# Attention values of four steps in one group instead of two, two steps to a PSUM bank, six buffers of transposed weights

## The chip, the cores and the metric

The program runs on one core of a Trainium2 chip. Five engines work side by side, each through its own queue in order: TensorE (PE in the rows; PEld is its loading of stationary operands), VectorE (DVE), ScalarE (ACT), GpSimd (POOL) and SyncE (SP), which issues most DMAs. They wait for each other by semaphores. The metric is the device time of one launch in microseconds; lower is better.

## What is computed

Three transformer-like blocks run one after the other on 256 tokens of width 1024, in fp32 with residual additions. The parts that the change touches are three attentions with softmax, each over 256 positions in two blocks of 128 queries:

```python
# block 0: window attention (8 heads, "A") and latent attention (8 heads, "B"), both from one projection
out_a = swa_sink_attention(a_q, a_k, a_v, sinks)
out_b = mla_attention(q_nope, q_rope, k_nope, k_rope, v)
h = h + concatenate([out_a, out_b]) @ w_out
# block 1: attention with decay, 16 heads ("C0" the first eight, "C1" the last eight)
s = einsum('bqhd,bkhd->bhqk', q_b, k) * scale + c_b - c_keys
out = einsum('bhqk,bkhd->bqhd', softmax(where(kpos <= qpos, s, -inf)), v) @ w_out
# block 2: attention of 8 heads ("M") beside a gated branch
y_a = moba_attention(q, k, v) @ moba_w_proj
```

Before and after them stand large products with weights (feed-forward layers, projections, an expert layer), which make up most of the time.

## The kernel before

The weights are streamed from HBM in units of 128 x 2048 numbers. Each is split on ACT into a rounded part (w_hi) and on DVE into the rest (w_lo), and a product on PE is three matmuls: high with high, high with low, low with high (lines 321, 322 and 325). Every program below is one list of instructions per engine, in an order written out by hand; nothing is scheduled later.

The class `Attention` handles one set of eight heads as eight **steps**: step r takes two heads of one block of 128 queries. Steps 0 to 3 are the first block, with 128 keys; steps 4 to 7 the second, with 256. In step s of its loop the engines do this:

- PE: scores of step s (line 981, and 986 for the mask of A and B), transposes of the weights of step s - 2 (L328), and **values** (L1016): weights times v, written into 128 columns of PSUM bank 4 (even steps) or 5 (odd steps), two heads in the upper and lower 64 partitions.
- ACT: the copy of finished values into the high part of the output (L1032), the copy of transposed weights from PSUM into one of four buffers (L1038, `ext`), the exponential of step s (L1046).
- DVE: the maximum of step s (L1070), inverse sum and scaling of step s - 1 (L1085, L1095), and last the subtraction that makes the low part of the values (L1103). Its signal is called `o_lo`.

`values_at` says which values belong to which step: at every odd s two steps, s - 5 and s - 4. So values of steps (0, 1) come at s = 5, (2, 3) at 7, (4, 5) at 9, (6, 7) at 11. In M the last two go alone: (4, 5) and 6 at s = 9, 7 at s = 10. Values of step r wait for the subtraction of step r - 2, because they use the same bank.

A and B run in one chain of 21 steps, B eight steps behind A (so step 13 of the chain is step 5 of B); C0 and C1 likewise. From chain step 9 (A) or 10 (C0) on, one product of the output projection (`tensor_begin`, three matmuls that read a_both) is put behind each step; it waits for the `o_lo` of one step of A or C0. In chain steps 16, 17 and 18 a product on the values of B or C1 stands at the head of the step (`tensor_begun_rest`, reading x_both), which waits for `o_lo` of step 0, 1, 2 of B or C1; the rest follows behind step 20. In the chain of C, ACT splits a weight unit behind chain step 18, and DVE makes its low part behind chain step 19, ahead of the subtractions of step 20. M runs alone, with a whole weight unit of matmuls behind each of its steps up to 8, and then `out_part`, the products of its output.

Of the kernel before, what the change touches and what calls it, by code (L numbers as in the profile page):

```python
# [16 lines left out]
P = 128  # L17
# [128 lines left out]
def build(nc, a, stop=None):  # L146
    with ExitStack() as ctx:
        def sb(name, cols, dt=F32):
            return ctx.enter_context(nc.sbuf_tensor(name, [P] + list(cols), dt))
# [35 lines left out]
        f_hi, f_lo = f_both[:, :, 0, :], f_both[:, :, 1, :]  # L185
        stat = sb("stat", [5, 2 * HEADS_C])
        arena = sb("arena", [17408])
        banks = ctx.enter_context(nc.psum_tensor("banks", [P, 8, BLK], F32))
# [15 lines left out]
        def view(at, *dims):  # L204
            return shaped(arena[:, at:at + int(np.prod(dims))], *dims)
# [717 lines left out]
        alibi_bf = one_j.bitcast(BF16).rearrange("p (h k) -> p h k", h=HEADS_A)  # L923

        class Attention:
            def __init__(self, key, heads, keys, q, k, v, out, sc, ex, bias=None, sink=None, wide=False, prev=None,
                         diagonal=False, base=0, masks=None, more=None, paired=8):
                self.key, self.heads, self.keys, self.q, self.k, self.v, self.out = key, heads, keys, q, k, v, out
                self.sc, self.ex, self.bias, self.sink, self.wide, self.prev = sc, ex, bias, sink, wide, prev
                self.diagonal, self.base, self.masks, self.paired = diagonal, base, masks, paired  # L930
                self.ext = [mid[:, i, :] for i in range(2)] + ([more[:, i, :] for i in range(2)] if more is not None else [])
                self.steps = [(n, h0) for n in range(NT) for h0 in range(0, heads, 2)]
                self.n_steps = len(self.steps) + (4 if self.wide or paired < len(self.steps) else 5)

# [29 lines left out]
            def tensor_step(self, pe, s):  # L964
                if self.at(s):
                    self.tensor_scores(pe, s)
                if self.at(s - 2):
                    self.tensor_weights(pe, s - 2)
                for r in self.values_at(s):
                    self.tensor_values(pe, r)  # L970

# [49 lines left out]
            def scalar_step(self, act, s):  # L1021
                for r in self.values_at(s - 1):
                    self.scalar_out(act, r)
# [29 lines left out]
            def vector_step(self, dve, s):  # L1053
# [36 lines left out]
                if self.at(s - 1):  # L1090
# [5 lines left out]
                    last.then_inc(*dve_done.mark("scaled", key, r))  # L1096
                for r in self.values_at(s - 1):
                    self.vector_out(dve, r)

# [33 lines left out]
        def up_to(n):  # L1133
# [13 lines left out]
        att_a = Attention("A", HEADS_A, up_to, lambda hd, n: qt_a[:, hd, n * P:(n + 1) * P], lambda hd: kt_a[:, 0, :],  # L1147
                          lambda hd, t: v_a[:, t, hd // 4, :], a_at(), None, ex_e, None, sinks, more=ext_e,
                          masks=lambda n, hd: alibi_bf[:, hd, (P if n == 0 else 0):T])
        att_b = Attention("B", HEADS_B, up_to, lambda hd, n: qt_b[0:WB, hd, n * P:(n + 1) * P], lambda hd: kt_b[0:WB, hd, :],  # L1150
                          lambda hd, t: v_b[:, t, hd, :], x_at(4), None, ex_e, prev="A", base=8, more=ext_e,
                          masks=lambda n, hd: causal_bf)

# [229 lines left out]
        def attend_c(half):  # L1383
            h0 = 8 * half
            return Attention(f"C{half}", 8, up_to, lambda hd, n: qt_c[0:WC, h0 + hd, n * P:(n + 1) * P],
                             lambda hd: kt_c[0:WC, h0 + hd, :], lambda hd, t: values_c[:, t, h0 + hd, :],
                             (a_at(), x_at(4))[half], None, ex_c, prev="C0" if half else None,
                             diagonal=True, base=8 * half, more=view(6272, 2, BLK))

# [205 lines left out]
        def pool_odd(pool):  # L1595
# [16 lines left out]
        att_m = Attention("M", HEADS_M, up_to, lambda hd, n: qt_m[:, hd, n * P:(n + 1) * P], lambda hd: kt_m[:, hd // 2, :],  # L1612
                          lambda hd, t: values_m[:, t, hd, :], a_at(), None, ex_m, diagonal=True, more=view(3072, 2, BLK), paired=6)
        PAIRS_M = ((4, 5), (6, 7), (4, 5), (6, 7), (6, 7), (4, 5), (6, 7), (6, 7), (6, 7))
# [1381 lines left out]
```

## Time and profile before

| | us |
|---|---|
| median of 3 runs | 2036.39 |
| lowest, highest run | 2036.25, 2036.99 |
| span of the profiled execution, first to last instruction | 2034.3 |
| matmul busy time on PE | 2021.4 (99%) |
| DVE busy | 1545.4 (76%) |
| ACT busy | 1076.5 (53%) |

No time of the profiled execution as a whole is given beside its span; the span lies 2.1 us under the median of the runs. The chain A and B stands between 227 and 270 us of the span, C0 and C1 between 716 and 789, M between 1064 and 1130. A row of the timeline gives the start, how long a group of like instructions took, the engine, the line, what is written and read, and the count; in brackets the idle time before it and what ended it. Ends of matmuls are modelled and overlap the next one; where PE's time goes is read from the starts. A matmul in fp32 shows as two records, so values of two steps with 128 keys are x8 in a row, and with 256 keys x16.

### The profile page before, as it was taken

The numbers are of one execution on the slowest core, as the hardware profiler recorded it, in microseconds if no ns is written. First come the engines' busy times: TensorE is split into PE (matmuls) and PEld (weight loads), VectorE is DVE, ScalarE is ACT, GpSimd is POOL, SyncE is SP. The second block draws the span as 40 slices with busy tenths as digits, with TensorE's granted clock in tenths as the row PEclk, the third lists the DMA queues.
The fourth block names the chain that finished last, engine by engine and source line by source line (L and its number), as shares of the span: only waits on it lengthen the run. The fifth ranks groups of instructions, "written<-read, shape, count | busy, mean of one in ns | idle before, by whom it ended". The sixth has DMA issues, their size and how long they took to land.

```text
span 2034.3 us, 26355 instructions
## 1 busy us (share of the span) xinstructions
PE 2021.4 (99%) x10387; PEld 1698.9 (84%) x10387; DVE 1545.4 (76%) x2466; ACT 1076.5 (53%) x1332; POOL 23.3 (1%) x38
## 2 busy tenths in 40 slices
PE   9999999999999999999999999999999999999998
PEld 7888788888888887888888888888888888888887
DVE  7886778876977566887676756999989857677675
ACT  6445664446444556444557556556566654444443
POOL 0000000000000000000000000000000000000000
PEclk9999999999999999999999999999999999999999
DMA  7654345554555442555554535466799998777773
GB/s 266 226 197 168 137 163 192 201 189 168 206 189 204 149 162 110 202 191 189 189 207 148 184 126 206 161 234 230 236 293 287 298 333 319 305 303 280 281 287 114
DMA packets 97033, 433.76 MB, mean 213 GB/s; under 512 B 7728, under 2 KB 41152, under 8 KB 52496
## 3 DMA queue, kind: packets, MB, share of 16 engines
q1 hardware_dynamic: 95584, 426.51, 59.0%
q0 software_dynamic: 1328, 5.58, 0.8%
q8 instruction: 83, 1.36, 0.3%
q14 instruction: 38, 0.31, 0.0%
HBM read 397.46 MB, written 34.60 MB: 212 GB/s over the span
## 4 chain that ended last, share of the span: by engine, by line
PE 96%; DVE 2%; ACT 1%; issue 0%; DMA 0%; SPq 0%; POOLq 0%; POOL 0%; DVEq 0%; ACTq 0%
PE banks L321 23%; PE banks L325 23%; PE banks L322 23%; PE banks L2177 13%; PE banks L2180 7%; PE banks L328 3%; PE banks L2400 1%; PE banks L981 1%; PE banks L1016 1%; DVE w_lo L281 1%; DVE arena L662 0%; PE banks L507 0%; PE banks L2240 0%; DMA raw<-in_w 0%; PE banks L406 0%
## 5 line engine op out<-in xcount | busy, mean ns | idle before, releaser
L281 DVE TENSOR_TENSOR w_lo<-raw,w_hi 128x2048 fp32r<-128x2048 f32 x334 | 763.9, 2290 | 269.7 <-ACT w_hi L276 268.0
L276 ACT ACTIVATE w_hi<-raw 128x2048 fp32r<-128x2048 f32 x335 | 640.4, 1914 | 471.6 <-PE banks L325 457.0
L321 PE MATMUL banks<-w_hi,x_both 128*128 128x512 f32 (+2 forms) x1488 | 581.0, 390 | 0.4 <-DVE mid L743 0.2
L325 PE MATMUL banks<-w_hi,x_both 128*128 128x512 f32 (+2 forms) x1488 | 577.0, 388 | 0.0
L322 PE MATMUL banks<-w_lo,x_both 128*128 128x512 f32 (+2 forms) x1488 | 576.8, 388 | 0.0
L321 PEld LDWEIGHTS banks<-w_hi,x_both 128*128 128x128 f32 x1488 | 279.3, 188 | 58.1 <-issue 1.1
L325 PEld LDWEIGHTS banks<-w_hi,x_both 128*128 128x128 f32 x1488 | 279.3, 188 | 56.9
L322 PEld LDWEIGHTS banks<-w_lo,x_both 128*128 128x128 f32 x1488 | 279.5, 188 | 54.8
L321 PE MATMUL banks<-w_hi,a_both 128*128 128x512 f32 x608 | 239.8, 394 | 0.3 <-DVE a_both L1103 0.2
L325 PE MATMUL banks<-w_hi,a_both 128*128 128x512 f32 x608 | 236.8, 390 | 0.0
L322 PE MATMUL banks<-w_lo,a_both 128*128 128x512 f32 x608 | 236.8, 389 | 0.0
L2177 PE MATMUL banks<-x_both,w_hi 128*128 128x512 f32 x640 | 203.7, 400 | 0.0
L662 DVE STREAM_TRANSPOSE arena<-mid 32x128 f32<-32x128 f32 x640 | 193.5, 302 | 9.1
L2177 PE MATMUL banks<-a_both,w_hi 128*128 128x512 f32 x512 | 160.8, 395 | 0.0
L2180 PEld LDWEIGHTS banks<-x_both,w_lo 128*128 128x128 f32 x640 | 120.2, 188 | 28.4
L321 PEld LDWEIGHTS banks<-w_hi,a_both 128*128 128x128 f32 x608 | 114.1, 188 | 25.1 <-issue 1.5
L325 PEld LDWEIGHTS banks<-w_hi,a_both 128*128 128x128 f32 x608 | 114.1, 188 | 24.2
L322 PEld LDWEIGHTS banks<-w_lo,a_both 128*128 128x128 f32 x608 | 114.2, 188 | 22.6
L2180 PE MATMUL banks<-x_both,w_lo 128*128 128x256 f32 x640 | 126.0, 278 | 0.0
L2180 PEld LDWEIGHTS banks<-a_both,w_lo 128*128 128x128 f32 x512 | 96.2, 188 | 22.7
L2180 PE MATMUL banks<-a_both,w_lo 128*128 128x256 f32 x512 | 100.6, 278 | 0.0
L2177 PEld LDWEIGHTS banks<-x_both,w_hi 128*128 128x128 f32 x640 | 97.4, 189 | 0.1
(238 smaller groups left out, 1669.7 us busy)
## 6 DMA issues: line engine op xcount, KB each, us to landing
raw<-in_w SPq DMA_DIRECT2D x337, 1024.0 KB, 4.8
parked_t<-arena SPq DMA_DIRECT2D x32, 512.0 KB, 9.6
arena<-parked_t SPq DMA_DIRECT2D x8, 2048.0 KB, 10.5
arena<-parked_a SPq DMA_DIRECT2D x32, 512.0 KB, 5.9
parked_a<-one_i SPq DMA_DIRECT2D x21, 512.0 KB, 7.6
parked_a<-mid SPq DMA_DIRECT2D x11, 512.0 KB, 8.1
raw<-in_w SPq DMA_DIRECT2D x12, 256.0 KB, 7.1
one_i<-in_alibi POOLq DMA_DIRECT2D x1, 1024.0 KB, 6.1
```

Of the source, the lines that this page charges most:

```text
L276: act.activation(w_hi[:, u % RING, :, :], raw[:, u % RING, :, :], ACT.Copy).then_inc(*act_done.mark("w_hi", u))
L281: e.tensor_tensor(w_lo[:, u % RING, :, :], raw[:, u % RING, :, :], f32(w_hi[:, u % RING, :, :]), ALU.subtract).then_inc(*dve_done.mark("w_ ...
L321: pe.matmul(out, hi, w_hi[:, s, b, 0:width], start=start, stop=False)
L322: pe.matmul(out, hi, w_lo[:, s, b, 0:width], start=False, stop=False)
L325: return pe.matmul(out, lo, w_hi[:, s, b, 0:width], start=False, stop=stop)
L328: return pe.transpose(out, src, ident[0:src.shape[0], 0:src.shape[0]])
L662: last = dve.transpose(dst[:, :, :, q, :], src[:, :, :, o, :])
L981: last = pe.matmul(bank[b][:, j * nk:(j + 1) * nk], self.q(h0 + j, n), self.k(h0 + j)[:, k0:k0 + nk], start=True, stop=not self.masks)
L1016: last = pe.matmul(out, self.v(rh + j, tiles[i]), self.ext_at(r)[:, (j * len(tiles) + i) * P:(j * len(tiles) + i + 1) * P], start=i == 0, ...
L2177: pe.matmul(out[:, :], w_hi[:, s, b, at:at + P], source(k).rearrange("p s t -> p (s t)"), start=k == 0, stop=False)
L2180: last = pe.matmul(out[:, 0:T], w_lo[:, s, b, at:at + P], source(k)[:, 0, :], start=False, stop=k == KC - 1)
L2400: last = pe.matmul(bank[banks[j // 4]][:, j % 4 * P:(j % 4 + 1) * P], hot_i[:, slot, j // 2, :, j % 2], hot_j[:, slot, 1 + k, j // 2, :, j ...
```

## The change

A table per attention now says which values come at which step: `BY_FOUR` for A and C0, `LAST_BY_TWO` for B and C1, `LAST_ALONE` for M. A group of four steps writes two banks, two steps beside each other in each bank, signals once at its end, and is read by one copy on ACT and one subtraction on DVE per bank (128 x 256 where two steps share the bank). A group waits for the subtractions of the group before it. Six buffers of transposed weights stand in place of four (`ext_more` is new). The wide attention of the third block (X) keeps the old functions.

```diff
+        BY_FOUR = {7: (0, 1, 2, 3), 11: (4, 5, 6, 7)}
+        LAST_BY_TWO = {7: (0, 1, 2, 3), 9: (4, 5), 11: (6, 7)}
+        LAST_ALONE = {7: (0, 1, 2, 3), 9: (4, 5, 6), 10: (7,)}
...
-                self.ext = [mid[:, i, :] for i in range(2)] + ([more[:, i, :] for i in range(2)] if more is not None else [])
+                self.ext = [mid[:, i, :] for i in range(2)]
+                if more is not None:
+                    self.ext += [more[:, i, :] for i in range(2)] + [ext_more[:, i, :] for i in range(2)]
...
             def values_at(self, s):
 
-                out = [s - 5, s - 4] if s % 2 and self.at(s - 4) and s - 4 < self.paired else []
-                return out + ([s - 3] if self.at(s - 3) and s - 3 >= self.paired else [])
+                return self.groups.get(s, ())
...
+            def group_before(self, group):
+
+                if group[0]:
+                    return dve_done["o_lo", self.key, group[0] - 1]
+                return dve_done["o_lo", self.prev, 7] if self.prev else None
...
+            def tensor_group(self, pe, group):
+                key = self.key
+                before = self.group_before(group)
+                if before:
+                    pe.wait_ge(*before)
+                for r in group:
+                    rn, rh = self.steps[r]
+                    tiles, at = self.keys(rn), r // 2 % 2 * P
+                    pe.wait_ge(*act_done["weights", key, r])
+                    for i in range(len(tiles)):
+                        for j in range(2):
+                            last = pe.matmul(bank[4 + r % 2][j * 64:(j + 1) * 64, at:at + P], self.v(rh + j, tiles[i]),
...
+                last.then_inc(*pe_done.mark("values", key, group[-1]))
+
+            def scalar_group(self, act, group):
+                act.wait_ge(*pe_done["values", self.key, group[-1]])
+                for members, hi, _, psum in self.group_outs(group):
+                    act.activation(hi, psum, ACT.Copy).then_inc(*act_done.mark("o_hi", self.key, members[-1]))
+
+            def vector_group(self, dve, group):
+                for members, hi, lo, psum in self.group_outs(group):
+                    dve.wait_ge(*act_done["o_hi", self.key, members[-1]])
+                    dve.tensor_tensor(lo, psum, f32(hi), ALU.subtract).then_inc(*dve_done.mark("o_lo", self.key, members[0]))
+                for r in group:
+                    dve_done.also("o_lo", self.key, r)
```

The last two lines give every step of a group the count of the group's last subtraction: whoever waits for `o_lo` of step 0 waits for both banks.

First place, PE in chain steps 15 and 16 of A and B. In the order before (old line numbers), from the transposes of B's step 5 to the product that waits for `o_lo` of B's step 0 (the last row):

```order
L328 MATMUL banks<-consts_sb,arena 128x128 [waits dve_done,act_done]
L328 MATMUL banks<-consts_sb,arena 128x128 x3
L1016 MATMUL banks<-arena 64x128 [waits act_done,dve_done]
L1016 MATMUL banks<-arena 64x128
L1016 MATMUL banks<-arena 64x128 [waits act_done,dve_done]
L1016 MATMUL banks<-arena 64x128
L321 MATMUL banks<-w_hi,a_both 128x512 [waits dve_done]
L322 MATMUL banks<-w_lo,a_both 128x512
L325 MATMUL banks<-w_hi,a_both 128x512
L321 MATMUL banks<-w_hi,x_both 128x512 [waits dve_done,act_done]
```

The same place after (L989 is the values, L322 the first matmul of a product):

```order
L329 MATMUL banks<-consts_sb,arena 128x128 x3
L989 MATMUL banks<-arena 64x128 [waits act_done,dve_done]
L989 MATMUL banks<-arena 64x128
L989 MATMUL banks<-arena 64x128 [waits act_done]
L989 MATMUL banks<-arena 64x128
L989 MATMUL banks<-ext_more,arena 64x128 [waits act_done]
L989 MATMUL banks<-ext_more,arena 64x128
L989 MATMUL banks<-ext_more,arena 64x128 [waits act_done]
L989 MATMUL banks<-ext_more,arena 64x128
L322 MATMUL banks<-w_hi,a_both 128x512 [waits dve_done]
L323 MATMUL banks<-w_lo,a_both 128x512
L326 MATMUL banks<-w_hi,a_both 128x512
```

Behind it comes the same product on x_both. The values of steps 0 and 1 of B have moved down from chain step 13 to 15; one product on a_both now lies between them and the product that reads their result.

Second place, DVE from chain step 14 to the end of the chain, before (L1070 maximum, L1085 inverse, L1095 scaling, L1103 subtraction):

```order
L1095 TENSOR_SCALAR arena<-arena,stat 128x256
L1103 TENSOR_TENSOR x_both<-banks,x_both 128x128 [waits act_done] x2
L1070 TENSOR_REDUCE stat<-banks 128x2 [waits pe_done]
L1085 RECIPROCAL stat<-stat 128x2 [waits act_done]
L1095 TENSOR_SCALAR arena<-arena,stat 128x256 [waits dve_done]
L1095 TENSOR_SCALAR arena<-arena,stat 128x256
L1085 RECIPROCAL stat<-stat 128x2 [waits act_done]
L1095 TENSOR_SCALAR arena<-arena,stat 128x256 [waits dve_done]
L1095 TENSOR_SCALAR arena<-arena,stat 128x256
L1103 TENSOR_TENSOR x_both<-banks,x_both 128x128 [waits act_done] x6
```

And after (L1122, L1137, L1147 and L1002 are the same four):

```order
L1147 TENSOR_SCALAR arena<-arena,stat 128x256
L1122 TENSOR_REDUCE stat<-banks 128x2 [waits pe_done]
L1137 RECIPROCAL stat<-stat 128x2 [waits act_done]
L1147 TENSOR_SCALAR arena<-arena,stat 128x256 [waits dve_done]
L1147 TENSOR_SCALAR arena<-arena,stat 128x256
L1137 RECIPROCAL stat<-stat 128x2 [waits act_done]
L1147 TENSOR_SCALAR arena<-arena,stat 128x256 [waits dve_done]
L1147 TENSOR_SCALAR arena<-arena,stat 128x256
L1002 TENSOR_TENSOR x_both<-banks,x_both 128x2x128 [waits act_done] x2
L1002 TENSOR_TENSOR x_both<-banks,x_both 128x128 [waits act_done] x4
```

The subtractions of steps 0 and 1 of B stood behind the scaling of step 14; now they are one with those of steps 2 and 3, behind the scaling of B's step 7.

## Rows read from the trace of the kernel before

**Rows 1.** Page, part 1: busy time, share of span and instructions by engine.

```profile
PE 2021.4 (99%) x10387; PEld 1698.9 (84%) x10387; DVE 1545.4 (76%) x2466; ACT 1076.5 (53%) x1332; POOL 23.3 (1%) x38
```

**Rows 2.** Busy time by stretch; PEclk is the granted clock, 1.00 is 2.4 GHz.

```profile
core 0: us, PE busy (x) PEld busy (x) DVE busy (x) ACT busy (x) POOL busy (x), PEclk, DMA share, GB/s
226.00:246.00 20.00, 18.30 (x142) 14.34 (x142) 18.48 (x75) 14.93 (x62) 0.00 (x0) 1.00 0.25 98
...
240.49:248.05 7.56, 6.62 (x63) 5.37 (x62) 7.46 (x26) 6.38 (x23) 0.00 (x0) 1.00 0.00 0
755.27:764.35 9.08, 8.87 (x81) 7.43 (x80) 8.79 (x27) 7.24 (x24) 0.00 (x0) 1.00 0.27 110
```

**Rows 3.** Timeline of PE, chain steps 14 and 15 of A and B.

```profile
256.70 0.60 PE L981 MATMUL banks<-arena 96*128 96x256 f32 x2
...
258.88 0.60 PE L981 MATMUL banks<-arena 96*128 96x256 f32 x2
...
260.45 0.66 PE L1016 MATMUL banks<-arena 128*64 128x128 f32 x8
261.04 0.50 PE L321 MATMUL banks<-w_hi,a_both 128*128 128x512 f32 x1
...
261.85 0.40 PE L321 MATMUL banks<-w_hi,x_both 128*128 128x512 f32 x1
```

**Rows 4.** Timelines of DVE and ACT: subtractions of B, and 128x256 operations.

```profile
226.10 0.42 DVE L1129 TENSOR_TENSOR arena<-arena 128x256 f32<-128x256 f32 x1
...
226.44 0.42 DVE L1131 TENSOR_TENSOR arena<-arena 128x256 f32<-128x256 f32 x1
...
261.95 0.45 ACT L1032 ACTIVATE x_both<-banks 128x128 fp32r<-128x128 f32 x2
...
262.83 0.48 DVE L1103 TENSOR_TENSOR x_both<-banks,x_both 128x128 fp32r<-128x128 f32 x2
```

**Rows 5.** Timelines of PE, DVE and ACT, end of the chain of C.

```profile
779.00 0.40 PE L321 MATMUL banks<-w_hi,x_both 128*128 128x512 f32 x1
...
780.19 0.48 DVE L1103 TENSOR_TENSOR x_both<-banks,x_both 128x128 fp32r<-128x128 f32 x2
...
783.38 1.91 ACT L276 ACTIVATE w_hi<-raw 128x2048 fp32r<-128x2048 f32 x1
...
785.31 2.29 DVE L281 TENSOR_TENSOR w_lo<-raw,w_hi 128x2048 fp32r<-128x2048 f32 x1 [1.51 <-ACT w_hi L276]
787.52 0.48 DVE L1103 TENSOR_TENSOR x_both<-banks,x_both 128x128 fp32r<-128x128 f32 x2
...
787.86 0.49 PE L321 MATMUL banks<-w_hi,x_both 128*128 128x512 f32 x1
```

**Rows 6.** Timelines of DVE and PE, chain steps 6 to 11 of A and B.

```profile
240.49 0.48 DVE L1103 TENSOR_TENSOR a_both<-banks,a_both 128x128 fp32r<-128x128 f32 x2
240.92 0.69 DVE L1070 TENSOR_REDUCE stat<-banks 128x2 f32<-128x512 f32 x1
...
244.89 0.48 DVE L1103 TENSOR_TENSOR a_both<-banks,a_both 128x128 fp32r<-128x128 f32 x2
...
249.25 0.48 DVE L1103 TENSOR_TENSOR a_both<-banks,a_both 128x128 fp32r<-128x128 f32 x2
...
245.13 0.63 PE L328 MATMUL banks<-consts_sb,arena 128*128 128x128 f32 x4 [0.94 <-DVE arena L1095]
...
249.66 0.39 PE L328 MATMUL banks<-consts_sb,arena 128*128 128x128 f32 x2
249.98 1.09 PE L1016 MATMUL banks<-arena 128*64 128x128 f32 x16
251.00 0.50 PE L321 MATMUL banks<-w_hi,a_both 128*128 128x512 f32 x1
```

**Rows 7.** Timeline of PE, the end of M.

```profile
1122.50 1.09 PE L1016 MATMUL banks<-mid,arena 128*64 128x128 f32 x16
1123.89 0.66 PE L1016 MATMUL banks<-arena 128*64 128x128 f32 x8 [0.30 <-DVE a_both L1103]
1124.48 0.50 PE L321 MATMUL banks<-w_hi,a_both 128*128 128x512 f32 x1
```

More of the change, by code:

```diff
@@ L923, in build @@
         alibi_bf = one_j.bitcast(BF16).rearrange("p (h k) -> p h k", h=HEADS_A)
+        BY_FOUR = {7: (0, 1, 2, 3), 11: (4, 5, 6, 7)}
+        LAST_BY_TWO = {7: (0, 1, 2, 3), 9: (4, 5), 11: (6, 7)}
+        LAST_ALONE = {7: (0, 1, 2, 3), 9: (4, 5, 6), 10: (7,)}
         class Attention:
             def __init__(self, key, heads, keys, q, k, v, out, sc, ex, bias=None, sink=None, wide=False, prev=None,
[L927 removed]
+                         diagonal=False, base=0, masks=None, more=None, groups=None):
                 self.key, self.heads, self.keys, self.q, self.k, self.v, self.out = key, heads, keys, q, k, v, out
                 self.sc, self.ex, self.bias, self.sink, self.wide, self.prev = sc, ex, bias, sink, wide, prev
[L930 to L931 removed]
+                self.diagonal, self.base, self.masks, self.groups = diagonal, base, masks, groups
+                self.ext = [mid[:, i, :] for i in range(2)]
+                if more is not None:
+                    self.ext += [more[:, i, :] for i in range(2)] + [ext_more[:, i, :] for i in range(2)]
                 self.steps = [(n, h0) for n in range(NT) for h0 in range(0, heads, 2)]
[L933 removed]
+                self.n_steps = len(self.steps) + 4
             def col(self, i, s):
@@ L949, in values_at, with group_outs @@
             def values_at(self, s):
-                out = [s - 5, s - 4] if s % 2 and self.at(s - 4) and s - 4 < self.paired else []
-                return out + ([s - 3] if self.at(s - 3) and s - 3 >= self.paired else [])
+                return self.groups.get(s, ())
[3 more added lines that the diff above has]
+                return dve_done["o_lo", self.prev, 7] if self.prev else None
+            def group_outs(self, group):
+                for b in range(2):
+                    members = [r for r in group if r % 2 == b]
+                    if members:
+                        rn, first_at = self.steps[members[0]][0], members[0] // 2 % 2
+                        cols = slice(rn * P, (rn + 1) * P)
+                        hi, lo = (side.rearrange("p (a b) t -> p b a t", b=2)[:, b, first_at:first_at + len(members), cols]
+                                  for side in self.out)
+                        psum = bank[4 + b][:, first_at * P:(first_at + len(members)) * P]
+                        yield members, hi, lo, psum.rearrange("p (a q) -> p a q", q=P)
@@ L968, in tensor_step @@
                     self.tensor_weights(pe, s - 2)
-                for r in self.values_at(s):
-                    self.tensor_values(pe, r)
+                if self.values_at(s):
+                    self.tensor_group(pe, self.values_at(s))
             def tensor_scores(self, pe, s):
@@ L1021, in scalar_step @@
             def scalar_step(self, act, s):
-                for r in self.values_at(s - 1):
-                    self.scalar_out(act, r)
+                if self.values_at(s - 1):
+                    self.scalar_group(act, self.values_at(s - 1))
                 if self.at(s - 2):
@@ L1096, in vector_step @@
                     last.then_inc(*dve_done.mark("scaled", key, r))
-                for r in self.values_at(s - 1):
-                    self.vector_out(dve, r)
+                if self.values_at(s - 1):
+                    self.vector_group(dve, self.values_at(s - 1))
             def vector_out(self, dve, r):
@@ L1386, in attend_c @@
                              lambda hd: kt_c[0:WC, h0 + hd, :], lambda hd, t: values_c[:, t, h0 + hd, :],
-                             (a_at(), x_at(4))[half], None, ex_c, prev="C0" if half else None,
-                             diagonal=True, base=8 * half, more=view(6272, 2, BLK))
+                             ((a_hi, a_lo), (x_hi[:, 4:8, :], x_lo[:, 4:8, :]))[half], None, ex_c, prev="C0" if half else None,
+                             diagonal=True, base=8 * half, more=view(6272, 2, BLK), groups=(BY_FOUR, LAST_BY_TWO)[half])
         att_c = [attend_c(0), attend_c(1)]
@@ L1612, in build @@
         att_m = Attention("M", HEADS_M, up_to, lambda hd, n: qt_m[:, hd, n * P:(n + 1) * P], lambda hd: kt_m[:, hd // 2, :],
-                          lambda hd, t: values_m[:, t, hd, :], a_at(), None, ex_m, diagonal=True, more=view(3072, 2, BLK), paired=6)
+                          lambda hd, t: values_m[:, t, hd, :], (a_hi, a_lo), None, ex_m, diagonal=True, more=view(3072, 2, BLK), groups=LAST_ALONE)
         PAIRS_M = ((4, 5), (6, 7), (4, 5), (6, 7), (6, 7), (4, 5), (6, 7), (6, 7), (6, 7))
```

9 lines of the change are left out of this document (6 added, 3 removed).

## The prediction

> **What bounds the kernel now.** Read the busy times first: matmuls cover 99% of the span on PE [rows 1], DVE 76%, ACT 53%. A shorter copy on ACT or subtraction on DVE therefore gains nothing by itself; it counts only where PE waits for it. But matmul ends are modelled, so the 99% also hide small pauses around short matmuls, and those are read from the starts in PE's timeline. Then look at the stretches of the attention chains: between 240.49 and 248.05 DVE is busy 7.46 of 7.56 us, between 755.27 and 764.35 8.79 of 9.08 [rows 2]. There DVE paces the chain, and PE stands still for it, once for 0.94 us [rows 6]. So the change acts at two kinds of places: what a group of values costs PE, and what it does to the waits of PE for DVE.
>
> **What a group costs.** Chain step 14 has no values and takes 258.88 - 256.70 = 2.18 us; step 15 is alike but has eight records of values and takes 261.85 - 258.88 = 2.97 [rows 3]. The difference is 0.79. Eight records more cost 1.09 - 0.66 = 0.43 inside a group [rows 3, 6]. So a group has a fixed price of 0.79 - 0.43 = 0.36 us, whatever its length. The number of groups goes from 4 to 2 in A and C0, from 4 to 3 in B and C1, and in M (1122.50 and 1123.89 being counted as one for the moment) from 4 to 3: 7 groups fewer, 7 x 0.36 = 2.5 us gross.
>
> **M.** Here PE has a weight unit behind every step, so the removed group is gained whole: -0.36. Moreover step 6 had to wait for the subtraction of step 4 in the same bank, since it starts at 1123.89 and not straight behind the sixteen records of 1122.50 [rows 7]. Now step 6 has its own columns. A group of 24 records would end its place at 1122.50 + 1.02 + 0.43 = 1123.95 (1.02 is what sixteen records take to the next start, 249.98 to 251.00 [rows 6]) in place of 1124.48 [rows 7]: -0.53. The last group, step 7, now waits for the subtractions of the whole group before, but four products lie between, some 3 us (one takes 261.85 - 261.04 = 0.81 [rows 3]), and two copies and two subtractions of under 0.5 us each [rows 4] fit in; without that cover it would cost about 1 us. M: -0.89.
>
> **A and C0.** The values of steps 0 and 1 move from chain step 5 to 7, those of 4 and 5 from 9 to 11. PE reaches step 6 0.79 us sooner, but DVE sets the pace. Follow DVE from the maximum of step 7 at 240.92 to the end of the scaling before 249.25, which releases the transposes at step 11 [rows 6]. The subtraction at 240.49 is gone, so this stretch may begin earlier by the whole 0.79 of PE. At 244.89 two subtractions of 128 x 256 stand in place of two of 128 x 128. A 128 x 256 operation on DVE takes 0.42 and the next starts after 0.34 [rows 4], so the pair takes 0.76 in place of about 0.40: +0.36. The scaling ends 0.79 - 0.36 = 0.43 earlier, at 248.82. PE follows by 0.24 (244.89 to 245.13 [rows 6]), so the transposes of step 11 start at 249.06 in place of 249.66: -0.60. Then come 32 records in place of 16: +0.86. Net +0.26, taken as +0.3. The gain of two groups, -0.72, would be there only if PE had not to wait at step 11; if DVE gains nothing, it is +0.86. I take the worked value, since the row of the wait is in this very stretch. C0 has the same order and a DVE as full [rows 2]; I take +0.3 there too, with the same bounds.
>
> **B and C1.** This is the dearest part. The product at the head of chain step 16 waits for `o_lo` of step 0. Before, that subtraction was long done, and PE went on without a wait at 261.85 [rows 3]. Now it is one with those of steps 2 and 3, which DVE makes only behind the scaling of step 7, at 262.83 [rows 4]. Two subtractions of 0.34 and 0.42 put its end at 262.83 + 0.76 = 263.59. PE, with eight records more at this step, would be there at 261.85 + 0.43 = 262.28. Both sides lie 0.79 earlier, because step 13 has lost its values and everything up to here hangs on PE; the difference stays: a wait of 263.59 - 262.28 = 1.31. The ACT copies, at 261.95 behind the exponential [rows 4], end before 262.83 also at twice the width, so they are not in it. With the removed group: 1.31 - 0.36 = +0.95. The same for C1: 780.19 + 0.76 - (779.00 + 0.43) = 1.52 [rows 5], less 0.36: +1.16. What is queued behind the wait are the transposes of step 6, step 17 and the remaining products; nothing else can run on PE meanwhile. Bounds: the exponential of step 7 might come up to 0.4 earlier, since DVE has no subtraction before its maximum (0.5 and 0.8), or the copies come into the path, 0.3 more (1.25 and 1.45).
>
> **The tails.** A group of two now signals once, so the copy of its first step starts about one copy later, 0.22 (half of the 0.45 for two [rows 4]). In the chain of A and B this holds up the values of steps 6 and 7 by about 0.1. In the chain of C, ACT's weight split starts behind these copies at 783.38, DVE's low part behind that at 785.31, and the subtractions of steps 6 and 7 behind it at 787.52; PE takes their result at 787.86 without a reserve [rows 5]. Here 0.22 shifts through, and 0.24 more (half of the pair's 0.48) because both subtractions must now be done: 0.46. Together +0.6, between 0 and 1.1.
>
> **A rule that speaks against the change.** The row first: over 226 to 246 PE is busy 18.30 of 20.00 us, including the wait of 0.94, and the granted clock is 1.00 throughout, the 2.4 GHz level [rows 2, 6]. The Trainium skill, "TensorE: Matmul & The Clock Gate" (Part 1, on the HAM clock gate), says that the reduced clock is the default and that an engine left idle falls back to it. By the row, waits of 1.3 and 1.5 us among dense work leave the clock alone; by the rule they might not, and that is a rival below.
>
> **Sum.** 0.3 + 0.3 + 0.95 + 1.16 + 0.6 - 0.89 = +2.4 us on the profiled execution's span of 2034.3, that is 2036.7. The span lies 2.1 under the median of the runs; with that, **2038.8 us**, 0.12% above before. About 0.2% (4.1 us) is what a measurement of this kernel can tell from no change, so the forecast is: no difference, with a lean to slower.
>
> **Rivals.** (1) *The waits are covered.* If the subtractions of B and C1 come before PE needs them and DVE lets A and C0 go ahead, the gross gain stays: 2.5 + 0.53 = 3.05, 2033.3 us. For it speaks the gap at every group; against it that DVE reaches these subtractions 0.5 us after PE wants to go on already in the old order of steps 2 and 3 (262.83 against 262.28). (2) *The waits pile up.* If DVE's earlier start in A and C0 comes to nothing (+0.86 each), and copies and tails reach their bounds: 0.86 + 0.86 + 1.25 + 1.45 + 1.1 - 0.36 = +5.2, 2041.6 us, slower. It decides at step 9, where PE's wait of 0.94 ends: if that point does not move up, this is the case. (3) *The clock falls.* At the waits of chain step 16 the granted clock drops to 1.2 GHz; each microsecond of work then costs one more. From 779.00 to 787.86 [rows 5] are 8.9 us of such work; if both chains ran it at the low level, +17.7 on top, some 2056 us, clearly slower. It decides from 1.7 us of work at the low level (4.1 - 2.4). The row on the clock speaks against it. (4) *It does less than it says.* Groups (4, 5) and (6, 7) of B and C1 do not share a bank and keep single copies; this is in the sum already, as only A and C0 and the first groups have one operation for two steps.
>
> **How the numbers follow.** The worked case has 0.70, the covered waits 0.12, the pile 0.10, the clock 0.05, and 0.03 stay for a gain larger than the counted one. All of the first two lie within 0.2%; slower by more: 0.10 + 0.05 = 0.15; faster by more: 0.03; same: 0.82. The range takes the worked case with the bounds of its terms (all low: -0.72 - 0.72 + 0.5 + 0.8 + 0 - 0.89 = -1.0, 2035.4; all high: the pile, 2041.6), rounded outward to 2035.0 to 2042.0; it leaves out the covered waits, the clock and the rest, 0.20.
>
> **What will show it.** In the profile after: rows of 16 and 32 value records at chain steps 7 and 11 and no values at 5 and 9; a wait of PE on DVE's subtraction of x_both of 1.2 to 1.6 us ahead of the first product on x_both in each chain (absent, rival 1); the transposes of step 11 about 0.6 us earlier after the chain's start; one row of 24 in M with no wait; a wait of some 0.5 us in C's tail; the granted clock at 1.00 over both chains (else rival 3). The forecast is wrong if the two chains together grow by more than 5.5 us or by nothing.

## The result, and the profile after

| | before | after |
|---|---|---|
| median, us (17 runs each) | 2036.64 | 2040.03 |
| lowest, highest run | 2036.10, 2037.15 | 2039.57, 2041.15 |
| span of the profiled execution | 2034.3 | 2038.5 |
| matmul busy time on PE | 2021.4 (99%) | 2021.5 (99%) |

The ratio is 1.0017, with a 95% interval from 1.0010 to 1.0023: 3.4 us slower, within the 0.2% that the prediction called no difference, but only just. The forecast was 2038.8, the range 2035.0 to 2042.0. The predicted gain did not show and the predicted loss did, larger than worked out: +3.4 in place of +2.4.

First the page after: part 1, then the row of part 5 for the first matmul of the products (columns: count | busy us, mean ns | idle before, and what ended most of it).

```profile
PE 2021.5 (99%) x10387; PEld 1699.6 (83%) x10387; DVE 1543.7 (76%) x2451; ACT 1076.4 (53%) x1317; POOL 23.3 (1%) x38
...
L322 PE MATMUL banks<-w_hi,x_both 128*128 128x512 f32 (+2 forms) x1488 | 581.1, 390 | 3.8 <-DVE x_both L1002 3.0
```

The same row of the page before:

```profile
L321 PE MATMUL banks<-w_hi,x_both 128*128 128x512 f32 (+2 forms) x1488 | 581.0, 390 | 0.4 <-DVE mid L743 0.2
```

DVE and ACT each have 15 instructions fewer than in [rows 1], and PE's busy time is the same; what is new stands first of all in one place of one row, 3.0 us of idle time that the subtraction into x_both ended. The list of PE's waits after (total us, times, longest) puts it first:

```profile
PE banks L322 <- DVE x_both L1002: 3.0, 3, 1.6
...
PE banks L329 <- DVE arena L1147: 1.5, 4, 0.5
PE banks L329 <- DVE one_i L1147: 1.0, 3, 0.5
...
PE banks L322 <- DVE banks L1113: 0.3, 1, 0.3
```

PE's timeline after shows the chain of A and B where the prediction looked. The rows answer to [rows 6] and [rows 3]: the transposes of chain steps 9 and 11, the values of B at step 15, and the product that reads them.

```profile
227.87 0.38 PE L1033 MATMUL banks<-arena 128*128 128x128 f32 x2
...
245.21 0.63 PE L329 MATMUL banks<-consts_sb,arena 128*128 128x128 f32 x4 [0.47 <-DVE arena L1147]
...
249.53 0.41 PE L329 MATMUL banks<-consts_sb,arena 128*128 128x128 f32 x2 [0.41 <-DVE arena L1147]
...
260.36 0.66 PE L989 MATMUL banks<-arena 128*64 128x128 f32 x8
260.85 0.61 PE L989 MATMUL banks<-ext_more,arena 128*64 128x128 f32 x8
261.38 0.50 PE L322 MATMUL banks<-w_hi,a_both 128*128 128x512 f32 x1
...
263.64 0.47 PE L322 MATMUL banks<-w_hi,x_both 128*128 128x512 f32 x1 [1.29 <-DVE x_both L1002]
...
273.33 0.39 PE L322 MATMUL banks<-w_hi,a_both 128*128 128x512 f32 x1
```

DVE's timeline after has the subtractions that end this wait and the one in the chain of C below; the first answers to the last of [rows 4]:

```profile
262.74 0.75 DVE L1002 TENSOR_TENSOR x_both<-banks,x_both 128x256 fp32r<-128x256 f32 x2
...
782.10 0.74 DVE L1002 TENSOR_TENSOR x_both<-banks,x_both 128x256 fp32r<-128x256 f32 x2
```

The same in the chain of C, PE's timeline after; it answers to [rows 5], and its first and last rows are the ends of the stretch that is measured below:

```profile
718.45 0.48 PE L322 MATMUL banks<-w_hi,x_both 128*128 128x512 f32 x1
...
766.47 0.41 PE L329 MATMUL banks<-consts_sb,one_i 128*128 128x128 f32 x2 [0.41 <-DVE one_i L1147]
...
776.89 0.63 PE L329 MATMUL banks<-consts_sb,one_i 128*128 128x128 f32 x4 [0.48 <-DVE one_i L1147]
...
782.99 0.47 PE L322 MATMUL banks<-w_hi,x_both 128*128 128x512 f32 x1 [1.55 <-DVE x_both L1002]
...
792.29 0.50 PE L322 MATMUL banks<-w_hi,x_both 128*128 128x512 f32 x1 [0.20 <-DVE x_both L1002]
...
793.78 0.39 PE L322 MATMUL banks<-w_hi,a_both 128*128 128x512 f32 x1
```

**Three stretches.** Ends of matmuls are modelled, so the cost of each part is read from starts on PE. The stretch of A and B goes from its first scores (227.26 before, 227.87 after) to the first product on a_both behind the chain (271.40, 273.33). That of C goes from the first product of the weight unit ahead of the chain (716.50, 718.45) to the product on a_both behind it (789.35, 793.78). That of M goes from its first scores (1063.64, 1068.11) to the first matmul behind its output (1136.36, 1140.46). All other parts of the program are the same, so the sum of the three should be the change of the whole:

| kernel | A and B | C | M | sum against before | median against before, ratio [95% interval] |
|---|---|---|---|---|---|
| before | 44.14 | 72.85 | 72.72 | | |
| after | 45.46 | 75.33 | 72.35 | +3.43 | +3.4, 1.0017 [1.0010, 1.0023] |
| e1_by_two | 44.20 | 73.21 | 72.33 | +0.03 | +0.2, 1.0002 [0.9992, 1.0011] |
| e2_a_c0_four | 44.19 | 73.73 | 72.35 | +0.56 | +0.4, 1.0002 [0.9993, 1.0012] |
| e3_b_c1_four | 45.38 | 74.83 | 72.33 | +2.83 | +3.1, 1.0015 [1.0005, 1.0024] |
| e4_m_two | 45.49 | 75.35 | 72.20 | +3.33 | +3.2, 1.0017 [1.0007, 1.0026] |
| e5_rest_later | 44.29 | 73.73 | 72.36 | +0.67 | +0.7, 1.0004 [0.9994, 1.0014] |
| e6_split_behind | 45.49 | 74.85 | 72.35 | +2.98 | +3.0, 1.0015 [1.0005, 1.0024] |
| e7_all | 44.20 | 73.17 | 72.35 | +0.01 | +0.1, 1.0001 [0.9991, 1.0011] |
| e8_two_split | 44.16 | 72.71 | 72.19 | -0.65 | -0.1, 0.9999 [0.9990, 1.0008] |
| e9_c0_last_two | 45.45 | 74.49 | 72.36 | +2.59 | +2.7, 1.0013 [1.0003, 1.0022] |
| e10_m_one_more | 44.18 | 72.73 | 75.11 | +2.31 | +2.6, 1.0011 [1.0001, 1.0020] |
| e11_first_four | 43.87 | 72.42 | 72.19 | -1.23 | -1.2, 0.9995 [0.9986, 1.0004] |

The sum agrees with the medians within about 0.3 us, but for e8 (0.55). A stretch that two kernels share comes out alike within 0.04, so the stretches tell apart what the medians cannot. The two spans differ by 4.2 and not by 3.4, mostly because the profiled execution after had lost 0.6 ahead of the first chain, where the two programs are alike.

### The profile page after: what moved, and what is told of

Same layout as the page of the kernel before. It is cut to its first block, busy times and chain, and to the rows that moved or that the text cites. A ratio compares the mean times of both kernels' runs of the same rounds, so it can differ in the third digit from the quotient of the medians.

```text
span 2038.5 us, 26301 instructions
## 1 busy us (share of the span) xinstructions
PE 2021.5 (99%) x10387; PEld 1699.6 (83%) x10387; DVE 1543.7 (76%) x2451; ACT 1076.4 (53%) x1317; POOL 23.3 (1%) x38
## 4 chain that ended last, share of the span: by engine, by line
PE 94%; DVE 4%; ACT 2%; issue 1%; DMA 0%; POOLq 0%; POOL 0%; DVEq 0%; ACTq 0%
PE banks L322 22%; PE banks L326 22%; PE banks L323 22%; PE banks L2229 13%; PE banks L2232 7%; PE banks L329 3%; PE banks L2452 1%; DVE w_lo L282 1%; PE banks L1033 1%; ACT w_hi L277 1%; PE banks L989 1%; DVE arena L663 0%; PE banks L508 0%; PE banks L2292 0%; DVE stat L1122 0%
## 5 line engine op out<-in xcount | busy, mean ns | idle before, releaser
L322 PE MATMUL banks<-w_hi,x_both 128*128 128x512 f32 (+2 forms) x1488 | 581.1, 390 | 3.8 <-DVE x_both L1002 3.0
L322 PEld LDWEIGHTS banks<-w_hi,x_both 128*128 128x128 f32 x1488 | 279.4, 188 | 62.3 <-issue 4.8
L322 PE MATMUL banks<-w_hi,a_both 128*128 128x512 f32 x608 | 239.7, 394 | 0.4 <-ACT arena L892 0.2
L322 PEld LDWEIGHTS banks<-w_hi,a_both 128*128 128x128 f32 x608 | 114.1, 188 | 25.1 <-issue 1.3
```

The source lines that it names most:

```text
L322: pe.matmul(out, hi, w_hi[:, s, b, 0:width], start=start, stop=False)
```

## The experiments

The theory after the result: the loss sits where PE waits for subtractions that now come behind B's and C1's last scaling; groups of four in A and C0 cost little, because DVE sets the pace there; M gains less than worked out. The rivals: the loss is the widened operations or the six buffers themselves, or it sits in A and C0.

**e1: everything in groups of two, all else as changed** (shared banks, one signal per group, six buffers, M). The last two lines of the edit are drawn together: each is one argument of the call that makes the attention named in front of it; so they are for e2, e3 and e11.

```diff
+        BY_TWO = {5: (0, 1), 7: (2, 3), 9: (4, 5), 11: (6, 7)}
-    (A) groups=BY_FOUR    (B) groups=LAST_BY_TWO    (C0, C1) groups=(BY_FOUR, LAST_BY_TWO)[half]
+    (A) groups=BY_TWO     (B) groups=BY_TWO         (C0, C1) groups=(BY_TWO, BY_TWO)[half]
```

> A, B, C0 and C1 take their values by two steps again (at steps 5, 7, 9, 11), but through the new group functions, with six buffers and one signal per group; M keeps its new groups. Theory (the time went into PE's wait for the first subtractions of B and C1, and a little into the waits of A and C0): no wait of over 0.3 us ahead of the first product on x_both; what stays are the tails of +0.1 and +0.4 and M's -0.4, so +0.2 us against the kernel before (between -0.4 and +0.8), about 2036.8. Rival (the new functions, their single signal or the six buffers cost time by themselves): +1.5 us or more although no group is longer than two steps.

Measured +0.2. So nearly all of the loss is in the tables; the buffers and the way a group is written leave 0.06 in A and B and 0.36 in C. PE's waits in e1 hold no wait of a product for x_both longer than 0.2:

```profile
PE banks L329 <- DVE arena L1148: 1.6, 3, 0.9
...
PE banks L322 <- DVE x_both L1003: 0.2, 1, 0.2
```

The remaining +0.36 in C sits in the tail: the first product behind the last subtractions starts 0.59 behind the matmul ahead of it (788.63 to 789.22), before 0.22 (787.64 to 787.86). By the code it is the one signal per group that brings this; no run has two signals again with all else as in e1.

**e2 and e3: one half each.** e2 has A and C0 in fours and B and C1 in twos, e3 the reverse.

```diff
 e2
-    (B) groups=LAST_BY_TWO    (C0, C1) groups=(BY_FOUR, LAST_BY_TWO)[half]
+    (B) groups=BY_TWO         (C0, C1) groups=(BY_FOUR, BY_TWO)[half]
 e3
-    (A) groups=BY_FOUR        (C0, C1) groups=(BY_FOUR, LAST_BY_TWO)[half]
+    (A) groups=BY_TWO         (C0, C1) groups=(BY_TWO, LAST_BY_TWO)[half]
```

> Groups of four in A and C0 alone; B and C1 by two, M as in the changed kernel. Theory: A and C0 cost +0.15 and +0.26 as in the profile of the changed kernel, tails +0.5, M -0.4, so +0.5 us against before (0 to +1.2), with no long wait ahead of the products on x_both. Rival (the 32 value records at step 11 are what is exposed, and B and C1 only carry the delay on): +2 us or more here, and most of the changed kernel's +3.4.

> The first group of four in B and C1 alone; A and C0 by two, M as in the changed kernel. Theory: the waits ahead of the first product on x_both come back, 1.2 to 1.6 us each, and the kernel stands at +2.4 to +3.0 us against before. In C1, part of the cost in the changed kernel (1.78 in place of the 1.16 worked out) is laid to the subtractions of C0 of twice the width at step 12, which hold up DVE's scaling for steps 13 and 14; if so, C1 costs about 0.4 less here, and PE's waits of 0.15 and 0.48 us on the scaling at those steps shrink. Rival (waits of A and C0): +0.5 us.

Measured +0.4 and +3.1. Against e1 the parts are: A -0.01, C0 +0.52, B +1.18, C1 +1.62. They add up to the changed kernel's 1.26 and 2.12 over e1 within 0.1, so the parts hardly act on each other. e2's total is near the expected +0.5, but C0 is twice what was expected and A nothing. In e3 the expectation for C1 was a miss: without C0's wide subtractions it was to cost some 0.4 less than the 1.78 that it was put at, and it cost 1.62; PE's wait at step 14 shrank from 0.48 to 0.21, the 0.15 at step 13 stayed. e3 has the two waits of PE, and in C1 a smaller one ahead of the transposes of chain step 14 (PE's timeline of e3):

```profile
775.77 0.63 PE L329 MATMUL banks<-consts_sb,one_i 128*128 128x128 f32 x4 [0.21 <-DVE one_i L1148]
...
781.87 0.47 PE L322 MATMUL banks<-w_hi,x_both 128*128 128x512 f32 x1 [1.56 <-DVE x_both L1003]
```

**e4: in M the values (0, 1) back to step 5.**

```diff
-        LAST_ALONE = {7: (0, 1, 2, 3), 9: (4, 5, 6), 10: (7,)}
+        LAST_ALONE = {5: (0, 1), 7: (2, 3), 9: (4, 5, 6), 10: (7,)}
```

> Everything as changed, but M's values of steps 0 to 3 by two again: (0, 1) at step 5, (2, 3) at 7, (4, 5, 6) at 9, 7 at 10. Worked out before the result: the group that goes is worth 0.36 us, which would be +0.36 here against the changed kernel. The changed kernel's trace shows another thing: with no values at step 5, PE comes to the weight unit 0.6 us sooner and waits there for ACT's sigmoid, which frees its PSUM banks. If that wait takes the whole gain, this kernel is even with the changed one, or up to 0.3 us faster, with the same -0.53 at the end of M, and there is no idle PE ahead of the unit at step 5.

Measured -0.3 by the medians (2039.75 and 2040.03, from two sets of runs), -0.15 in the stretch of M. With one group more M is shorter. In PE's timeline after, the weight unit of step 5 waits:

```profile
1100.37 0.47 PE L322 MATMUL banks<-w_hi,x_both 128*128 128x512 f32 x1 [0.32 <-DVE banks L1113]
```

The profile names the DVE operation that ended last before it. The code waits there for ACT: the product writes the banks that the sigmoid of the gates reads, and that one stands behind a load of its table (ACT's timeline after):

```profile
1095.74 1.91 ACT L277 ACTIVATE w_hi<-raw 128x2048 fp32r<-128x2048 f32 x1
1097.67 1.28 ACT L1832 ACT_TABLE_LOAD   x1
1098.96 1.27 ACT L1832 ACTIVATE arena<-banks,small 128x512 f32<-128x512 f32 x2
```

The sigmoid ends at 1100.23, 0.14 ahead of the product. With the values back at step 5, PE comes later and this wait is gone: e4's list of waits does not hold it.

**e5: the products on x_both one step later.**

```diff
-    if s in (N_CHAIN - 5, N_CHAIN - 4, N_CHAIN - 3):
-        tensor_begun_rest(pe, "mix0", o0 + 1, "B", 0, s - N_CHAIN + 5)
+    if s in (N_CHAIN - 4, N_CHAIN - 3, N_CHAIN - 2):
+        tensor_begun_rest(pe, "mix0", o0 + 1, "B", 0, s - N_CHAIN + 4)
 (the same in the chain of C)
```

> The changed kernel with the three products on the values of B and C1 one step later each (chain steps 17, 18 and 19 in place of 16, 17 and 18). Between the group of four and the first product that reads it PE now has also the transposes and the product on a_both of step 16, 0.36 + 0.79 = 1.15 us. Theory (the wait for the subtractions is bare latency, which other work can cover): the waits of 1.29 and 1.55 us shrink to about 0.15 and 0.4, -2.3 us against the changed kernel (-1.8 to -2.8), about +1.1 against before. Rival (the values themselves come late, PE only waits elsewhere, at the transposes or at the last group): less than 0.8 us gained, and a wait of about the same size at another line.

Measured +0.7, that is 2.8 less than after, the largest gain that was expected. Other work on PE, the transposes of step 16 and a product on a_both, now stands in the time of the wait. In A and B no wait is shown any more; in C 0.42 is left (PE's timeline of e5):

```profile
263.23 0.47 PE L322 MATMUL banks<-w_hi,x_both 128*128 128x512 f32 x1
...
781.40 0.47 PE L322 MATMUL banks<-w_hi,x_both 128*128 128x512 f32 x1 [0.42 <-DVE x_both L1002]
```

So 2.8 of the loss of 3.4 was these waits. The wide operations and the long groups are still in e5, so they are not the loss by themselves.

**e6: in the chain of C, DVE makes the low part of the weight unit behind the subtractions of the last step.**

```diff
-    if s == N_CHAIN - 2:
+    if s == N_CHAIN - 1:
         split_lo(dve, first["od_out"] + LEAD)
```

> The changed kernel with DVE's split of the weight unit at the end of the chain of C put behind the last subtractions in place of ahead of them. Theory (in C's tail the subtractions of steps 6 and 7 come late because they stand behind this split, which itself starts later by the single signal of the group): the wait of 0.2 us ahead of the product at 792.3 goes, -0.4 us against the changed kernel (-0.2 to -0.5). If the tail has another cause: no difference, or a new wait for the split's result some 2 us later.

Measured -0.5 against after; the stretch of C is 0.48 shorter. In the list of PE's waits for x_both one of three is gone, the one at 792.29:

```profile
PE banks L322 <- DVE x_both L1002: 2.8, 2, 1.6
```

**e7: e3's tables with e5 and e6** (A and C0 in twos, B and C1 in fours, both moves).

> Both edits (products one step later, split behind the subtractions), A and C0 by two, B and C1 with their first group of four, M as changed. By the terms as measured: B -0.36 + 0.13, C1 -0.36 + 0.4, tails 0, M -0.4, together -0.6 us against before (-1.2 to +0.3), which would make it even with or a little under the kernel before. If C1's extra 0.6 us stays without C0's wide subtractions, it ends at about 0.

Measured +0.1, above the expectation of -0.6 but inside its range: the gain of the removed groups in B and C1 goes into what is left of the waits, 0.15 and 0.42 in the same two places.

**e8: e1 with e4's table for M and with e6's move.**

> Groups of two steps everywhere in A, B, C0 and C1, with one signal per group and six buffers; in M values (0, 1) stay at step 5 and (2, 3) at step 7, (4, 5, 6) share one group at step 9, 7 alone at step 10; DVE makes the low part of the weight unit behind the subtractions of the last chain step. From the lengths of the stretches in the runs so far, against the kernel before: A and B +0.06 (all in twos), C +0.36 (all in twos) - 0.48 (low part later) = -0.12, M -0.52. Theory: -0.6, about 2036.0, a little faster than both kernels but near the limit of what can be told. Rival: with the tail of C in twos the low part of the weight unit becomes late itself, and the gain in C does not come: -0.1, about 2036.5.

The stretches give -0.65, as expected, but the median only -0.1: its runs scatter from 2035.60 to 2038.46. By the times alone this one is inconclusive.

**e9: the changed kernel with C0 in the groups of C1**, so that only its first group is one of four.

```diff
-    groups=(BY_FOUR, LAST_BY_TWO)[half]
+    groups=(LAST_BY_TWO, LAST_BY_TWO)[half]
```

> The changed kernel, with C0 in the groups of C1: (0 to 3) at step 7, (4, 5) at step 9, (6, 7) at step 11. Theory: the second part of what C0 costs (0.26 of 0.52) comes from the subtractions of (4 to 7), two of 128 x 256 on DVE behind the scaling of chain step 12, which push the maximum of chain step 13 and so the transposes of step 14. With groups of two there, PE's wait ahead of the four transposes of chain step 14 falls from 0.48 to about 0.2 and the stretch of C from 75.33 to about 75.05: -0.3 against the changed kernel. Rival: the wait at step 14 is C1's own, since step 13 lost its values: it stays at 0.48, and the additional group costs up to +0.36.

The mechanism was as expected, the size was not. The wait ahead of the transposes of step 14 falls from 0.48 to 0.22 (PE's timeline of e9):

```profile
776.24 0.63 PE L329 MATMUL banks<-consts_sb,one_i 128*128 128x128 f32 x4 [0.22 <-DVE one_i L1147]
```

But the stretch of C is 0.84 shorter, not 0.3. Of this only 0.26 arises at step 14; 0.58 is there already at the scores of step 12 (52.45 behind the start of the stretch in e9, 53.03 after). And against e3, which has C0 in twos, it is 0.34 shorter. So C0's +0.52 are two things of opposite sign: the first group of four gains 0.34, nearly the price of a group, and the second loses 0.84.

**e10: e8 with one group more in M.**

```diff
-        LAST_ALONE = {5: (0, 1), 7: (2, 3), 9: (4, 5, 6), 10: (7,)}
+        LAST_ALONE = {5: (0, 1), 7: (2,), 8: (3,), 9: (4, 5, 6), 10: (7,)}
```

> The kernel with groups of two and the later low part, and in M the group (2, 3) of step 7 cut into (2) at step 7 and (3) at step 8: the same records of values in one group more, at a place where PE has a whole weight unit behind each step. Theory: a group has a fixed price of 0.36 whatever its length, so the stretch of M grows by 0.36 (72.2 to 72.56) and the run by 0.3 to 0.4 over the kernel without the cut. Rival: the fixed price was only the waits in the chains of A, B and C, or the modelled ends: M grows by less than 0.1.

M grew by 2.92, which neither theory had. PE's timeline of e10 shows why, and still has the price:

```profile
1110.34 0.60 PE L329 MATMUL banks<-consts_sb,arena 128*128 128x128 f32 x4
1110.87 0.44 PE L990 MATMUL banks<-arena 128*64 128x128 f32 x4
...
1116.83 0.60 PE L329 MATMUL banks<-consts_sb,arena 128*128 128x128 f32 x4
1119.02 0.44 PE L990 MATMUL banks<-arena 128*64 128x128 f32 x4 [1.58 <-DVE a_both L1003]
...
1126.42 1.09 PE L990 MATMUL banks<-ext_more,arena 128*64 128x128 f32 x16 [0.83 <-DVE a_both L1003]
```

DVE's timeline of e10 has what the first of these waits is for:

```profile
1115.75 2.29 DVE L282 TENSOR_TENSOR w_lo<-raw,w_hi 128x2048 fp32r<-128x2048 f32 x1 [3.32 <-ACT w_hi L277]
...
1118.68 0.28 DVE L1003 TENSOR_TENSOR a_both<-banks,a_both 128x128 fp32r<-128x128 f32 x1
```

The group of step 3 waits for the subtraction of step 2, the group before it, which DVE makes at 1118.68, behind its split of the weight unit: 1.58 there. At step 9 the next group waits 0.83 for the subtraction of step 3. The price is read between the transposes of steps 7 and 8, where nothing waits. It takes 1116.83 - 1110.34 = 6.49 with four records of values. The kernel before (PE's timeline) has eight records in that place, and none in the next:

```profile
1109.32 0.60 PE L328 MATMUL banks<-consts_sb,arena 128*128 128x128 f32 x4
1109.85 0.66 PE L1016 MATMUL banks<-arena 128*64 128x128 f32 x8
...
1116.06 0.60 PE L328 MATMUL banks<-consts_sb,arena 128*128 128x128 f32 x4
1116.41 0.47 PE L321 MATMUL banks<-w_hi,x_both 128*128 128x512 f32 x1
...
1121.97 0.60 PE L328 MATMUL banks<-consts_sb,arena 128*128 128x128 f32 x4
```

That is 6.74 and 5.91. Eight records cost 0.83 and four 0.58, so four more cost 0.25 and a group as such 0.33. The fixed price is real, and close to the 0.36 of the prediction. Part of it lies ahead of the group: from the transposes to the first record pass 0.53, to a product with no group between 0.35.

**e11: e8 with the first group of four in A and C0 alone.**

```diff
-    (A) groups=BY_TWO         (C0, C1) groups=(BY_TWO, BY_TWO)[half]
+    (A) groups=LAST_BY_TWO    (C0, C1) groups=(LAST_BY_TWO, BY_TWO)[half]
```

> The kernel with groups of two, the later low part and M in (0, 1), (2, 3), (4, 5, 6), (7), with one change: A and C0 take (0 to 3) as one group at step 7 and keep (4, 5) at 9 and (6, 7) at 11. Theory: in C0 the first group of four is worth the fixed price of a group, since the stretch of C with the first group of four alone was 74.49 and with all in twos 74.83, all else alike; so C -0.34. In A PE stands for DVE at step 9 by 0.94 before and by 0.47 with the group at step 5 gone, so half to all of the price comes through: -0.1 to -0.36. Together -0.4 to -0.7 against the kernel with groups of two, -0.6 to -1.2 against the kernel before: 2035.2 to 2035.9. Rival: DVE sets the pace of the first half of both chains and nothing comes through: same as with groups of two, 2036.3.

Measured 2035.38 against 2036.57: -1.2 against before and, by their differences from before, 4.6 under the changed kernel. A gains 0.29 and C0 0.29 over e8. The interval of the ratio reaches 1.0004, so by that measure it is not told from before, and the gain is argued from two other figures: ten of its eleven runs lie under the lowest of the fifteen of before (2035.97), the eleventh 0.01 above it, and the stretches give the same -1.2. In its list of PE's waits no product waits for x_both any more, and the 0.94 of [rows 6] is 0.47:

```profile
PE banks L329 <- DVE arena L1148: 1.2, 4, 0.5
```

## Why the prediction was right, and where its sizes were off

| term | predicted | measured | read from |
|---|---|---|---|
| A | +0.3 | 0.0 | e2 - e1 |
| C0 | +0.3 | +0.52 | e2 - e1 |
| B | +0.95 | +1.18 | e3 - e1 |
| C1 | +1.16 | +1.62 | e3 - e1 |
| tails | +0.1, +0.46 | +0.06, +0.36 | e1 - before |
| M | -0.89 | -0.37 | after - before |
| sum | +2.4 | +3.4 | |

The sign of every term is right but A's, which is zero, and the forecast of no difference holds. What fails is the size of the sum. C0, B, C1 and M came out 1.4 dearer together than worked out, A and the tails 0.4 cheaper; that the sum is only 1.0 off is in part luck. The two chains together grew by 3.80, between the bounds of nothing and 5.5 that were to show the forecast wrong.

**What a group costs.** 0.36 predicted, 0.33 measured in e10. Right. The Trainium skill, "TensorEngine Tiling (Array Packing)" (Key Properties), says that a change of the tiling mode drains the engine; the values write 64 of the 128 partitions at a time, and the matmuls on either side of them all 128. By that rule a price at each group's edges is what one expects, and the trace's 0.33 for both edges together agrees; that this drain is the cause, no run here shows.

**The waits of B and C1.** The right place and the right reason. The waits were to be 1.31 and 1.52; the brackets say 1.29 and 1.55. By starts they are longer. In e1 the product on x_both starts 0.81 behind that on a_both, after it is 263.64 - 261.38 = 2.26: 1.45. In C it is 1.71. The step that failed set PE's start equal to DVE's end. DVE ends at 262.74 + 0.75 = 263.49, and PE starts 0.15 later; in A the prediction had used such a gap (the 0.24 at step 9), here it forgot it. The first matmul behind a wait also takes 0.47 in place of 0.40. For B that closes the sum: 1.45 + 0.07 - 0.33 = 1.19, for 1.18 measured.

**C1 besides.** The prediction let the whole 0.79 of step 13 arrive at step 16 ("everything up to here hangs on PE"). In C it does not: DVE adds a bias (L1113) ahead of each maximum and is nearly as late as PE. Between e1 and e3 the values of step 15 come 61.11 and 60.50 behind the start of the stretch: 0.61 arrives and 0.18 goes into the wait of 0.21 at step 14. That 0.18, the 0.19 more in the wait (1.71 for 1.52) and the slower first matmul make 0.44 of the 0.46 by which C1 was short.

**A and C0.** The working to step 12 was right in kind. The transposes of step 11 were to come 0.60 earlier behind the start of the stretch and came 0.74 earlier (22.40 and 21.66). After the start of the stretch the scores of step 12 come 24.70 in place of 24.55 in A, +0.15 (predicted +0.26), and 53.03 in place of 52.77 in C, +0.26. What was missed lies behind. In A the transposes of step 12 started 0.22 behind the matmul ahead of them (252.78 to 253.00); in e2 it is 0.06, so that small pause takes the 0.15. In C the second pair of wide subtractions (DVE's timeline after)

```profile
774.21 0.74 DVE L1002 TENSOR_TENSOR a_both<-banks,a_both 128x256 fp32r<-128x256 f32 x2
```

stands ahead of the bias and the maximum of step 13, where two of 128 x 128 took 0.48, and PE waits 0.48 at step 14 (0.21 in e3, where the pair is narrow). The prediction followed the first pair only, and took C0 to be like A ("the same order and a DVE as full"). And it counted A and C0 as one term each, while e9 and e11 show two: the first group of four gains 0.3, and the second costs 0.8 in C0 and, as the difference of e2 and e11, 0.3 in A. At step 9 PE saved a group of sixteen records, and soon after it stood still for DVE all the same: 0.41 in A ahead of the transposes of step 11, 0.41 in C ahead of those of step 10, where e9 has no wait for DVE.

**M.** The end of M came out to the hundredth: -0.53 worked out, -0.52 for e4, which has only that part. One row of 24 records without a wait stands there, as predicted (PE's timeline after):

```profile
1127.12 1.09 PE L989 MATMUL banks<-ext_more,arena 128*64 128x128 f32 x16
1128.05 0.61 PE L989 MATMUL banks<-mid,arena 128*64 128x128 f32 x8
1128.59 0.50 PE L322 MATMUL banks<-w_hi,a_both 128*128 128x512 f32 x1
```

The removed group was to be "gained whole", because a weight unit of work stands behind each step. It was the weight unit itself that was not free to start: 0.24 of the 0.79 came through at step 5, the rest became the wait for the sigmoid, and the 0.43 for the same records at step 7 had to be paid nevertheless. -0.36 became about +0.15.

**The tails.** +0.06 and +0.36 for 0.1 and 0.46; e6 took 0.48 out of C by the means that the chain of ACT and DVE suggested. The tail of C was right in kind and 0.1 too large.

**The rivals.** The waits were not covered. The pile was to be decided at step 9: its transposes moved up, from 17.87 to 17.34 behind the start, so it was not this. The clock did not fall, as the windows after show (columns as in [rows 2]):

```profile
247.00:273.00 26.00, 24.29 (x183) 18.85 (x182) 16.11 (x42) 16.88 (x47) 0.00 (x0) 1.00 0.22 82
771.00:795.00 24.00, 21.62 (x135) 16.45 (x134) 14.97 (x35) 13.60 (x33) 0.00 (x0) 1.00 0.08 26
...
2036.00:2038.00 2.00, 0.00 (x0) 0.00 (x0) 0.00 (x0) 0.00 (x0) 0.00 (x0) 0.50 0.70 262
```

The granted clock is 1.00, the 2.4 GHz level, over both waits. The Trainium skill, "TensorE: Matmul & The Clock Gate" (Part 1), says that an engine left idle falls back to the reduced clock. The trace agrees at the end of the program, where PE's last matmul starts at 2032.40 and the granted clock of the last row is 0.50, the 1.2 GHz level. The waits in the chains do not show it: the clock is 1.00 over these two, and over the 1.58 of e10 as well.

## What to carry to other kernels

Fewer and longer groups save a fixed price only where the engine that issues them sets the pace; ask at each group which wait the engine meets next, because the time saved ahead of that wait is gone. Joining steps makes the first result as late as the last: look who reads the first one, and put other work of that engine in between (e5) before joining. Where a table says which steps go together, try its entries one by one: here one entry gained 0.3 in A and in C0, the next one cost 0.3 and 0.8, and only the sum of the two was in the change.

## What the runs showed of the hardware

From the end of DVE's subtraction to the start of the matmul that waited for it pass 0.15 us, twice alike (263.49 to 263.64, 782.84 to 782.99). The bracket of a wait is shorter than what it costs by starts (1.29 and 1.45): the matmul before it is shown with 0.39, while in such a row of products the next one starts after 0.23. A load of ACT's table takes 1.28, the sigmoid starts 1.29 behind the load's start, and the load starts 0.02 behind the end of ACT's work ahead of it (1097.65). The Trainium skill, "ScalarE: Activation LUTs" (What ACT_TABLE_LOAD costs), gives 1283 ns for the load and a drain of some 1380 ns besides. The row agrees with the first and has no room for the second on either side. On PE a group of 64-partition values has its own price of 0.33, apart from its records.
